# All page and cache loads of the sample steps issued by one engine

**Profile.** The page is one execution under the profiler, slowest core; times in us unless marked ns, Lnnn a source line. Parts: engine busy times, 40 slices in busy tenths (PEclk is TensorE's granted clock), DMA queues, the critical chain, the costliest instruction groups (busy, mean ns, idle before and its releaser), DMA issues. The chain is left out here.

```text
span 2027.1 us, 30849 instructions
## 1 busy us (share of the span) xinstructions
PE 1880.9 (93%) x11702; PEld 1603.8 (79%) x11702; DVE 992.3 (49%) x1976; ACT 587.3 (29%) x982; POOL 116.9 (6%) x209
## 2 busy tenths in 40 slices
PE   7999999999687687999968999999999999999996
PEld 6777779999455355666658889999999999999995
DVE  5203441000374686665658174556546545555647
ACT  4221001111763475333322043122122122213113
POOL 0000000000100201323100001000000000000000
PEclk9999999999987689999979999999999999999998
DMA  6444447511713916999937215021112112102102
GB/s 219 169 174 168 168 169 291 198 45 45 197 5 100 356 40 226 383 382 386 344 131 237 84 42 172 22 62 41 33 50 62 31 31 62 41 21 62 42 11 107
DMA packets 138501, 274.14 MB, mean 135 GB/s; under 512 B 23625, under 2 KB 76506, under 8 KB 135898
## 3 DMA queue, kind: packets, MB, share of 16 engines
q1 hardware_dynamic: 116506, 154.33, 22.9%
q0 software_dynamic: 21888, 118.38, 15.9%
HBM read 243.24 MB, written 78.97 MB: 159 GB/s over the span
## 5 line engine op out<-in xcount | busy, mean ns | idle before, releaser
L2121 DVE TENSOR_TENSOR tl_x<-tl_x,tl_ps 128x512 f32<-128x512 f32 (+1 forms) x198 | 135.0, 686 | 195.6 <-PE tl_ps L2336 192.7
L499 PE MATMUL tl_ps<-tl_T_lo,tl_up_hi 128*128 128x364 f32 (+1 forms) x1008 | 222.2, 329 | 0.0
L499 PE MATMUL tl_ps<-tl_T_hi,tl_up_lo 128*128 128x364 f32 (+1 forms) x1008 | 222.2, 329 | 0.0
L499 PE MATMUL tl_ps<-tl_T_hi,tl_up_hi 128*128 128x364 f32 (+1 forms) x1008 | 222.2, 329 | 0.0
L499 PEld LDWEIGHTS tl_ps<-tl_T_hi,tl_up_hi 128*128 128x128 f32 x1008 | 174.9, 188 | 1.4
L499 PEld LDWEIGHTS tl_ps<-tl_T_hi,tl_up_lo 128*128 128x128 f32 x1008 | 174.8, 188 | 0.0
L499 PEld LDWEIGHTS tl_ps<-tl_T_lo,tl_up_hi 128*128 128x128 f32 x1008 | 174.7, 188 | 0.0
L469 PE MATMUL fr_ps<-fr_w_hi,h_hi 128*128 128x512 f32 x384 | 154.1, 401 | 2.4 <-DVE h_lo L365 2.4
L469 PE MATMUL fr_ps<-fr_w_lo,h_hi 128*128 128x512 f32 x384 | 152.8, 398 | 0.0
L469 PE MATMUL fr_ps<-fr_w_hi,h_lo 128*128 128x512 f32 x384 | 152.7, 398 | 0.0
L2336 PE MATMUL tl_ps<-tl_dn_lo,tl_f_hi 128*128 128x512 f32 x360 | 140.3, 390 | 0.0
(11 more groups left out here) (313 smaller groups left out, 3424.7 us busy)
## 6 DMA issues: line engine op xcount, KB each, us to landing
out_s<-in_cache POOLq DMA_DIRECT2D x8, 4080.0 KB, 20.6
all_lead<-in_w_up SPq DMA_DIRECT2D x44, 512.0 KB, 4.7
fr_raw<-in_w_in POOLq DMA_DIRECT2D x9, 2048.0 KB, 8.9
pg_pages<-in_pool POOLq DMA_DIRECT2D x64, 256.0 KB, 6.4
pg_pages<-in_pool SPq DMA_DIRECT2D x64, 256.0 KB, 7.1
pg_odds<-in_pool SPq DMA_DIRECT2D x64, 256.0 KB, 7.8
zs<-fr_zt SPq DMA_DIRECT2D x48, 256.0 KB, 2.0
tl_dn_raw<-in_w_down SPq DMA_DIRECT2D x22, 512.0 KB, 3.7
```

The costliest lines, as they stand in the source:

```text
L499: last = pe.matmul(out[:, n * 512:n * 512 + b - a], lhs, rhs[:, a:b], start=(i == 0), stop=(i == len(pairs) - 1))
L2121: dve.tensor_tensor(x, x, banks[m % len(banks)][0:n, :], ALU.add).then_inc(added, 1)
```

**Old kernel.**

| item | value |
|---|---|
| median of three runs | 2030.85 us |
| profiled execution / its span | 2028.93 us / 2027.1 us |
| PE busy | 1880.9 us (93%) |
| DVE busy | 992.3 us (49%) |
| ACT busy | 587.3 us (29%) |
| POOL busy | 116.9 us (6%) |
| queue q1, hardware | 154.33 MB, 22.9% of the 16 engines' span |
| queue q0, software | 118.38 MB, 15.9% of the 16 engines' span |

**Reference program.**

```python
past = kvb_pool[page_table].reshape(B, past_len, 2, H_B, HEAD_DIM)      # 8 x 32 pages of 128 rows x 512
full_b = jnp.concatenate([past, new_kvb], axis=1)
z = jnp.einsum('bqhd,blhd->bhql', q, k) * (HEAD_DIM ** -0.5) + sb_bias
log_1m = jnp.where(mask, jax.nn.log_sigmoid(-z), 0.0)
suffix = lax.cumsum(log_1m, axis=3, reverse=True) - log_1m
a = jnp.where(mask, jnp.exp(jax.nn.log_sigmoid(z) + suffix), 0.0)
o_b = jnp.einsum('bhql,blhd->bqhd', a, v)

for g, (window, dilation) in enumerate(((128, 1), (512, 4), (2048, 16))):
    full = jnp.concatenate([kva_bufs[g], new_rows], axis=1)
    # each new row attends to the rows at multiples of dilation inside its window
    new_kva.append(full[:, -lg:])                                       # shifted cache: an output
```

**Change tried.** SyncE now issues all four groups of every step, in order, and GpSimd issues none. GpSimd's copies of the two smaller caches follow directly on the arrival of the prompt's rows.

```diff
-            load_pages(sp, G, a, (0, 1), 0, 2)
+            load_pages(sp, G, a, (0, 1, 2, 3), 0, 2)
             sp.wait_ge(turned, t_at[LONG, turns[LONG] - 1] + 1)
-            load_pages(sp, G, a, (0, 1), 2, 3)
+            load_pages(sp, G, a, (0, 1, 2, 3), 2, 3)
...
             for t in range(2, QT):
                 pool.wait_ge(row_in[t], 16)
-            pool.wait_ge(G["table_in"], 16)
-            load_pages(pool, G, a, (2, 3), 0, 2)
             extra_pool(pool)
-            pool.wait_ge(turned, t_at[LONG, turns[LONG] - 1] + 1)
-            load_pages(pool, G, a, (2, 3), 2, 3)
...
-            load_pages(sp, G, a, (0, 1), 3, 4)
+            load_pages(sp, G, a, (0, 1, 2, 3), 3, 4)
...
-            load_pages(sp, G, a, (0, 1), 4, STEPS, v_done)
+            load_pages(sp, G, a, (0, 1, 2, 3), 4, STEPS, v_done)
...
-        @block.gpsimd
-        def _(pool):
-            load_pages(pool, G, a, (2, 3), 3, STEPS, v_done)
```

**Forecast.** SyncE's serial issuing was to become the sample stage's bound: 267 us from 783 us ends at about 1050 us instead of 991; about 47 of those 59 us reach the end, giving 2078 us, range 2060 to 2095.

**Outcome.** New time over old: 1.0303, so slower.

The kernel takes 2091.69 us after the change (median of 4 runs, 2088.84 to 2092.64), where it took 2030.38 us before (median of 4): 1.0303 times as long, with a 95% interval of 1.0281 to 1.0326. The profiled execution took 2088.84 us, its span 2086.9 us.

What follows compares the result with a forecast made beforehand.

Steps and rivals of the forecast that it cites:

- the gaps between groups of four pages: Sample stage, SyncE: 4.43 us per further group is the issuer's own pace, register reads included, not a queue pushing back.
- The price of 4.43 us for four pages: SyncE's issuing: 16 pages took 15.18 us and 8 pages 6.31 us, so each further group costs 8.87 / 2 = 4.43 us.
- slack at the last turn: End of sample stage: of 59 us later issuing only about 47 reach the end; before, the turn began 20 us after its load's issue.
- some 7 us: End of sample stage: the last turn begins this long after SyncE's last issue, at about 1057 us.
- 267 us: SyncE's issuing for steps 3 to 23: 14 x 17.7 + 7 x 2.5 + 2, from 783 to about 1050 us.
- the estimate of 2.5 us: SyncE's issuing for one cache step in the sample stage, from 1.24 to 1.38 us for two of its transfers.
- 17.7: Sample stage: us of SyncE's issuing per stick-breaking step with all four groups, 4 MB at 237 GB/s.
- three small loads: SyncE's issuing in the sample stage: these add 2 us to the sum.
- the 47 us that were forecast: The sample stage, and the tail behind it that keeps TensorE busy, end about this much later.
- the earlier cache copies: GpSimd's copies, started earlier by the change, lie off the path that sets the time.
- The strongest case against the forecast: Sample stage: SyncE's gaps vanish with GpSimd's software queue, time about 2029 us; no own chance, within 0.2% had 0.04.

**Why the prediction was right, and which of its terms were too small.**

The prediction was 2078 us with a range of 2060 to 2095, slower; measured were 2091.69 us, 3.3 us inside the upper end. The direction and the mechanism held. Three terms of the sum were too small, one of them on a path that was not the real one, and the stage's loads began later than was reckoned.

**The main cause.** With all loads on SyncE, that engine's serial work per page, reading the page number from the table into a register, then issuing, is slower than the transfers and TensorE. A step of 16 pages takes 18.1 us of SyncE (below), while three steps together, two with pages and one with caches, took 30.7 us before. The three steps now take 39.1 us (both are the mean spacing of the last six steps with caches). Before, SyncE spent 67.7 us of the sample stage waiting for buffers to come free; after, none. Two runs show it from both sides: with constant page numbers in place of the reads, all loads still on SyncE and on one queue, the kernel took 2026.95 us; with the loads left shared between SyncE and GpSimd and each page number read three times it took 2089.85 us, which is the change's 2091.69 us within its spread.

**That the gaps between groups of four pages are SyncE's own pace and not a queue pushing back: right.** The price of 4.43 us for four pages had been taken from two bursts of issues, 16 pages in 15.18 us and 8 pages in 6.31 us. Only the second ran where the DMA engines were about half used (share 0.54 at 760 to 800 us); at the first the share was 0.92 (650 to 700 us). But the pace held in the changed kernel (16 pages in 15.14 us at 866.62 us), and when the reads were taken out, 16 pages were issued in 7.5 to 10.4 us. In the run with each number read three times, a further read cost 0.55 us, of which the load instruction itself is 0.27 us. The Trainium skill says (DMA: Bandwidth & Descriptors, "Latency and other measured facts") that a `tensor_load` has a floor of about 600 ns. The traces here come out lower, and the measurement decides.

Issuing 4 MB of pages from one engine took 18.1 us, while at the 386 GB/s that the hardware queue alone carried with constant page numbers the transfers would be through in about 11 us. The Trainium skill says (DMA: Bandwidth & Descriptors, "Issuing engines are not separate DMA queues") that initiating DMAs on several engines saves only sequencer time, "which is usually small relative to the DMA itself". The first half agrees with this case: one queue alone carried the full rate. The second doesn't hold here: the issuing took longer than the transfers.

**That slack at the last turn would hide part of the loss: right, but by another path than the one named.** The last load was issued 70.4 us later than before (1061.4 against 991.0 us), but the last turn, TensorE's transposing of the last loads, began only 60.5 us later, as 20 us of slack shrank to 9.7 us. The prediction let the last turn follow the last issue by some 7 us. In the trace the last turn waits for no load: it follows TensorE's own work on the last group of pages. That group was issued by 1057.4 us, its turn began at 1062.25 us after a wait of 4.37 us, and the last turn came 8.9 us after that, where it came 7.15 us after it before. The last 4.0 us of issuing, of cache loads, ran beside this. That 7 us came as near to 9.7 us as it did is partly luck. The tail behind kept its length (1015.7 against 1016.4 us).

**What was too small.** The loads that SyncE issues in the sample stage belong to fourteen steps with 16 pages each and seven with caches. Issuing them was put at 267 us and took 274.7 us (786.7 to 1061.4 us). The seven cache steps took 20.5 us instead of 17.5: their four loads took 2.1 to 4.0 us a step, where the estimate of 2.5 us had been stretched from two loads. The fourteen page steps took 18.1 us instead of 17.7, 5 us in all, as single issues were at times held longer than 0.33 us (up to 1.2 us); three small loads took 1 us less than was reckoned. The last turn was put 7 us behind the last issue and came 9.7 us behind it. After its wait of 4.37 us TensorE turned the last group of pages in 1.97 us, where eight matmuls of a turn took 1.04 us before: after this idle time the granted clock was 0.50, the level of 1.2 GHz (1062 to 1065 us), and 0.87 in the 6 us up to the last turn, where it was 1.00 before. These terms add 7.7 + 2.7 = 10.4 us to the 47 us that were forecast. The remaining 3 to 4 us are the later start: SyncE came to these loads at 786.7 us instead of 782.9 us. This is not of the change as far as the traces show: the transfer of the bias, which SyncE issues ahead of the first page, already began at 655.19 us instead of 651.61 us. With constant page numbers SyncE came to these loads later still, at 789.6 us, and the kernel was as fast as before; in the changed kernel, where SyncE sets the pace from there on, a late start goes into the time.

**That the earlier cache copies lie off the path: right.** With only the loads of the stage before put on SyncE and the copies started at once, the kernel took 2029.36 us, as long as before. The strongest case against the forecast was that the gaps between SyncE's groups vanish once GpSimd's software queue is gone. It didn't come about: without GpSimd's page loads, 16 pages still took 15.14 to 15.86 us.

**What to carry to other kernels.**

Price the issuing of transfers as work on an engine: read from the timeline how long one issuer takes from group to group, register reads included, and compare it with the time that the bound stage has for them. As long as the issuer waits for slots of buffers it is free to take more (here the third of a step's four groups of loads cost nothing that can be told from noise, the fourth some 60 us); once those waits are gone, every further load lengthens the stage. The sum comes out in this case: SyncE's work in the stage grew from 140.4 us (208.1 us less 67.7 us of waits) to 274.7 us; the waits took up 67.7 us of these 134.3 us, and with the 3.8 us of later start the other 66.6 us make up the 70.4 us by which the last load was late. Where addresses come from a table, the reads can cost more than the issuing (0.55 us against 0.33 us here), and loads split over two engines are worth it for the reads alone, even where one queue could carry all the bytes.

**What the runs showed of the hardware.**

The issue of a transfer held its engine for long while many copies were in flight. In the stage before the sample stage, after GpSimd had issued 10 MB of cache copies, 32 pages took SyncE 53.12 us from first to last in the changed kernel, against 34.07 us for 32 pages later on, and one issue lasted 16.8 us where the median was 0.33 us. In the kernel before, whose copies were issued behind nearly all of the early page loads, 16 of these took SyncE 15.18 us. The changed kernel with constant page numbers showed the long issues too (44.93 us for those 32 pages, one issue of 17.4 us). It cost nothing here, since the pages were needed much later. That the copies are the reason was not tried by itself.
